# Layer 1's token factors moved from the residual into rotation tables, values' scale and gate rows; token sums that wait for their own half; indexer keys turned half by half

### What is the reference?

```
h = rmsnorm(x, norm_in[i])           # x * rsqrt(mean(x*x over features) + eps) * gain
...
# layer 1
q, k, v, qi, ki, wi, z = split(h @ w_in)
q, k, qi, ki = rope(q), rope(k), rope(qi), rope(ki)     # x1*cos - x2*sin, x2*cos + x1*sin
score = sum over heads of relu(qi . ki * IDX_DIM**-0.5) * wi * IDX_HEADS**-0.5, causal
idx = top_k(score, 256)              # then softmax attention over the selected keys
y = (o * silu(z)) @ w_out
x = x + y
gate = sigmoid(rmsnorm(x, ple_norm[i]) @ ple_w_gate[i])
x = x + (p[i] @ ple_w_proj[i]) * gate
```

### What does the change do?

The residual is no longer multiplied by the token factors ahead of layer 1: `x_norm` and `next_input` go, and `x_cut` cuts the raw units with the gain, half 0 two units at a time at gate jobs 12 to 15, half 1 right behind the first key job. The factors enter later. `tab` multiplies the sine and cosine tables of a half by them (two DVE instructions in place), the indexer weights get them in `key_back`, the values by the scale of the ACT copy out of PSUM. z of layer 1 is emptied as in layer 0: DVE times a factor row, then SiLU in place on ACT. The two rows are made by `row_out(half, "row")` into a new buffer `z_row`.

`sums(half)` waits for the last addition of its own half (`summed`). `diagonal` is a step of its own and is left out where no row is needed (twice in layer 1's tail). Several of these steps move: rows one job later in `wo_stage` and `gate0`, half 0's second sums from gate job 12 to 13, layer 1's `sums(1)` behind the first query job, the tail's `sums(0)` from the second gate job to the third. In the tail `p_split` also goes ahead of `x_cut`. The keys of half 0 are turned back ahead of the second key job, and the scores wait for the half that they need. The DMA scratch setting goes from 2048 to 1024.

```diff
@@ -256,7 +256,7 @@
-                proj(lay, i, job, ["zs"], {"zs": 1, "z_st%d" % slot: 1}, slot=slot, base=base,
+                proj(lay, i, job, ["zr"], {"zr": 1, "zs": 1, "z_st%d" % slot: 1}, slot=slot, base=base, rb=rows_at[job // 4],
@@ -518,7 +518,7 @@
-    add_at, cut_lo, sums_at = {}, {0: [], 1: []}, {}
+    add_at, cut_lo, sums_at, summed = {}, {0: [], 1: []}, {}, {}
@@ -527,42 +527,30 @@
-        add("sq_unit", {"xsq": 1, "xsum": 0 if first else 1}, n=n, half=half, first=first, slot=slot, ready=add_at[(half, n)])
+        s = add("sq_unit", {"xsq": 1, "xsum": 0 if first else 1}, n=n, half=half, first=first, slot=slot, ready=add_at[(half, n)])
+        summed[half] = s.after["xsum"]
     def sums(half):
-        s = add("sums", {"b_full": 1, "tok_ms": 1, "tok_rs": 1}, ring="B", jobs=1, freed=["tok_ms"], half=half, acc=now["xsum"])
-        add("dg", {"dg_hi": 1, "dg_lo": 1}, half=half, rs=s.after["tok_rs"])
+        s = add("sums", {"b_full": 1, "tok_ms": 1, "tok_rs": 1}, ring="B", jobs=1, freed=["tok_ms"], half=half, acc=summed[half])
-    def row_out(half):
-        s = add("rb", {"b_full": 1, "rb": 1}, ring="B", jobs=1, freed=["rb"], half=half, dg=now["dg_lo"])
+    def diagonal(half):
+        add("dg", {"dg_hi": 1, "dg_lo": 1}, half=half, rs=sums_at[half])
+
+    def row_out(half, dest):
+        s = add("rb", {"b_full": 1, "rb": 1}, ring="B", jobs=1, freed=["rb"], half=half, dest=dest, dg=now["dg_lo"])
-    def x_cut(half, units, gain, act_free, ready="xadd"):
+    def x_cut(half, units, gain, act_free):
-            s = add("x_cut", {"hi": 1, "lo": 1}, d=d, half=half, gain=GAINS[gain], act_free=act_free, name=ready,
-                    ready=xn_at[(half, d)] if ready == "xn" else add_at[(half, d)])
+            s = add("x_cut", {"hi": 1, "lo": 1}, d=d, half=half, gain=GAINS[gain], act_free=act_free,
+                    ready=add_at[(half, d)])
-
-    def x_norm(half, units, rb):
-
-        for d in units:
-            s = add("x_norm", {"xn": 1}, d=d, half=half, rb=rb, saved=saved[(half, d)])
-            xn_at[(half, d)] = s.after["xn"]
-
-    def next_input(half, units, rb, act_free):
-
-        x_norm(half, units[:2], rb)
-        for k, d in enumerate(units):
-            x_cut(half, [d], "in1", act_free, ready="xn")
-            x_norm(half, units[k + 2:k + 3], rb)
-
-    xn_at, saved = {}, {}
@@ -602,8 +590,10 @@
-            if k == 14 and lay == 0:
-                row_at[1] = row_out(1)
+                if lay == 0:
+                    diagonal(1)
+            if k == 15 and lay == 0:
+                row_at[1] = row_out(1, "gz")
@@ -645,8 +635,8 @@
-            if k in (14, 15):
-                next_input(0, list(range(4 * (k - 14), 4 * (k - 13))), row_at["next0"], end[0])
+            if k >= 12:
+                x_cut(0, range(2 * k - 24, 2 * k - 22), "in1", end[0])
@@ -654,16 +644,16 @@
-            saved[(half, n)] = add("save_x", {"x2_st": 1}, n=n, half=half, ready=q.after["xadd"]).after["x2_st"]
+            add("save_x", {"x2_st": 1}, n=n, half=half, ready=q.after["xadd"])
-            if k == 2:
-                row_at[0] = row_out(0)
-            if k == 12:
+                diagonal(0)
+            if k == 3:
+                row_at[0] = row_out(0, "gz")
+            if k == 13:
-            if k == 13:
-                row_at["next0"] = row_out(0)
+                diagonal(0)
@@ -688,18 +678,18 @@
-                    if i in (0, 1):
-                        x_cut(0, range(4 * i, 4 * i + 4), "ple1", last[0])
+                if j == 0 and i in (0, 1):
+                    x_cut(0, range(4 * i, 4 * i + 4), "ple1", last[0])
-                if j == 0 and i == 1:
+                if j == 0 and i == 2:
@@ -713,7 +703,7 @@
-    read_by["G"] = ("rb", now["rb"])
+    read_by["G"] = ("gr", now["gr"])
@@ -727,11 +717,14 @@
-                wide=keys > CW, t=t, h=h, keys=keys, q_ready=lo_at["kiT"], q_ld=qi_ready[t],
+                wide=keys > CW, t=t, h=h, keys=keys, q_ready=lo_at["kiT%d" % (t // 4)], q_ld=qi_ready[t],
-    fk = [key_job(1, 0, 0, parts=cut_lo[0]).after["fk"]]
-    sums(1)
+    fk = [key_job(1, 0, 0, parts=cut_lo[0], gz_free=now["gr"]).after["fk"]]
+    x_cut(1, range(KD), "in1", gate_end[1])
+
+    def scale_tables(half):
+        add("tab", None, half=half, cs=cs.after["cs_ld"], rs=sums_at[half])
@@ -747,28 +740,33 @@
-        rope_job(1, 2, t, slot, extra_inc={"st%d" % slot: 1, "vcopy": 1}, st_before=now["st%d" % slot], ring=ring)
+        rope_job(1, 2, t, slot, extra_inc={"st%d" % slot: 1, "vcopy": 1}, st_before=now["st%d" % slot], ring=ring,
+                 rs=sums_at[t // 4])
+    scale_tables(0)
-    rb = row_out(1)
-    read_by["G"] = ("rb", now["rb"])
-    next_input(1, list(range(KD)), rb, gate_end[1])
+    sums(1)
+    rots = [key_back(1, 0, fk[0], rs=sums_at[0]).after["rot"]]
-    fk.append(key_job(1, 0, 1, parts=cut_lo[1]).after["fk"])
-    rots = [key_back(1, job, fk[job]).after["rot"] for job in range(2)]
+    rows_at = [row_out(0, "row")]
+    diagonal(1)
+    fk.append(key_job(1, 0, 1, parts=cut_lo[1], gz_free=now["gr"]).after["fk"])
+    scale_tables(1)
+    lo_at["kiT0"] = key_split(1, 0, rots[0])
-    for job in range(2):
-        lo_at["kiT"] = key_split(1, job, rots[job])
+    rots.append(key_back(1, 1, fk[1], rs=sums_at[1]).after["rot"])
+    rows_at.append(row_out(1, "row"))
+    lo_at["kiT1"] = key_split(1, 1, rots[1])
@@ -964,6 +962,7 @@
+        z_row = sb("z_row", S)
@@ -1039,8 +1038,8 @@
-        def row_half(half):
-            return gz[:, half * CW:(half + 1) * CW]
+        def row_half(half, dest):
+            return (gz[:] if dest == "gz" else z_row[:])[:, half * CW:(half + 1) * CW]
@@ -1453,7 +1452,7 @@
                 elif k == "x_cut":
-                    act_e.wait_ge(sem[n["name"]], n["ready"])
+                    act_e.wait_ge(sem["xadd"], n["ready"])
@@ -1487,7 +1486,7 @@
-                    nc.scalar.activation(row_half(n["half"]), bank(s.banks[0]), ACT.Copy).then_inc(sem["rb"], 1)
+                    nc.scalar.activation(row_half(n["half"], n["dest"]), bank(s.banks[0]), ACT.Copy).then_inc(sem["rb"], 1)
@@ -1537,8 +1536,6 @@
-                elif k == "silu_room":
-                    act_e.wait_ge(sem["rot"], n["rot"])
@@ -1552,20 +1549,12 @@
-                        if n["lay"] == 0:
-                            at = gz[:, slot * CW:(slot + 1) * CW]
-                            act_e.wait_ge(sem["zr"], s.after["zr"])
-                            nc.scalar.activation(at, at, ACT.Silu).then_inc(sem["zs"], 1)
-                        else:
-                            act_e.wait_ge(sem["a_full"], s.after["a_full"])
-                            if n["base"] and n["job"] == 7:
-                                act_e.wait_ge(sem["found"], n["side_read"])
-                            elif s.before["z_st%d" % slot]:
-                                act_e.wait_ge(sem["z_st%d" % slot], s.before["z_st%d" % slot])
-                            nc.scalar.activation(gate_rows(s), bank(b), ACT.Silu).then_inc(sem["zs"], 1)
+                        at = gate_rows(s)
+                        act_e.wait_ge(sem["zr"], s.after["zr"])
+                        nc.scalar.activation(at, at, ACT.Silu).then_inc(sem["zs"], 1)
-                        act_e.wait_ge(sem["xn"], s.before["xn"])
+                        act_e.wait_ge(sem["gr"], n["gz_free"])
@@ -1594,8 +1583,10 @@
-                        c = n["slot"] * CW + 256
-                        nc.scalar.activation(p1[:, c:c + 256], bank(b)[:, 256:512], ACT.Copy).then_inc(sem["vcopy"], 1)
+                        act_e.wait_ge(sem["tok_rs"], n["rs"])
+                        c, t = n["slot"] * CW + 256, n["job"]
+                        nc.scalar.activation(p1[:, c:c + 256], bank(b)[:, 256:512], ACT.Copy,
+                                             scale=rs[:, t:t + 1]).then_inc(sem["vcopy"], 1)
@@ -1708,11 +1699,15 @@
-                elif k == "x_norm":
-                    u = x_unit(n["d"], n["half"])
-                    dve.wait_ge(sem["rb"], n["rb"])
-                    dve.wait_ge(sem["x2_st"], n["saved"])
-                    nc.vector.tensor_tensor(u, u, row_half(n["half"]), ALU.mult).then_inc(sem["xn"], 1)
+                elif k == "tab":
+                    dve.wait_ge(sem["cs_ld"], n["cs"])
+                    dve.wait_ge(sem["tok_rs"], n["rs"])
+                    t = 4 * n["half"]
+                    factor = rs[:, t:t + 4].unsqueeze(2).to_broadcast([P, 4, HALF])
+                    linked(nc.vector.tensor_tensor(sin_all[:, t:t + 4], sin_all[:, t:t + 4], factor, ALU.mult))
+                    linked(nc.vector.tensor_tensor(cos_all[:, t:t + 4], cos_all[:, t:t + 4], factor, ALU.mult))
+                elif k == "silu_room":
+                    dve.wait_ge(sem["rot"], n["rot"])
@@ -1782,12 +1777,16 @@
-                    if name == "z" and n["lay"] == 0:
+                    if name == "z":
-                        if s.before["z_st%d" % slot]:
```

(18 more changed lines are left out.)

### Where does the old version spend its time?

The page is one execution under the profiler, slowest core; times in us unless marked ns, Lnnn a source line. Parts: engine busy times, 40 slices in busy tenths (PEclk is TensorE's granted clock), DMA queues, the critical chain, the costliest instruction groups (busy, mean ns, idle before and its releaser), DMA issues.

```text
span 1323.9 us, 19397 instructions
## 1 busy us (share of the span) xinstructions
PE 1283.7 (97%) x6746; PEld 1095.2 (83%) x6746; DVE 818.6 (62%) x1602; ACT 598.0 (45%) x1181; POOL 502.6 (38%) x679
## 2 busy tenths in 40 slices
PE   9999999999999998999799999999999999999997
PEld 8888889999998876887578888888889998877885
DVE  7444555555557445436878899967887776344234
ACT  8422255544454123212335576686566664135222
POOL 1531045454548422233410334231356656422200
PEclk9999999999999998999999999999999999999999
DMA  5232522111202331232221233242222212431122
GB/s 206 74 122 70 146 90 76 48 57 49 71 30 92 120 104 56 80 88 63 73 80 47 81 105 96 88 135 91 94 81 81 73 48 67 133 104 37 52 64 88
DMA packets 94639, 111.16 MB, mean 84 GB/s; under 512 B 10192, under 2 KB 56528, under 8 KB 94544
## 3 DMA queue, kind: packets, MB, share of 16 engines
q1 hardware_dynamic: 94544, 109.92, 26.9%
HBM read 78.96 MB, written 27.79 MB: 81 GB/s over the span
## 4 chain that ended last, share of the span: by engine, by line
PE 87%; DVE 8%; ACT 3%; issue 2%; POOL 1%; POOLq 0%; DVEq 0%; ACTq 0%
PE psum L2039 25%; PE psum L2040 25%; PE psum L2041 25%; PE psum L2277 5%; PE psum L2261 3%; PE psum L2245 2%; DVE act_lo L1658 2%; DVE act_lo L1719 1%; PE psum L2103 1%; DVE xr L1715 1%; PE psum L2187 1%; PE psum L2085 1%; DVE p L1865 0%; DVE xr L1872 0%; PE psum L2069 0%
## 5 line engine op out<-in xcount | busy, mean ns | idle before, releaser
L2039 PE MATMUL psum<-act_hi,ring_lo 128*128 128x512 f32 x640 | 253.7, 396 | 1.0 <-DVE act_lo L1658 0.7
L2041 PE MATMUL psum<-act_hi,ring_hi 128*128 128x512 f32 x640 | 251.6, 393 | 0.0
L2040 PE MATMUL psum<-act_lo,ring_hi 128*128 128x512 f32 x640 | 251.3, 393 | 0.0
L1391 POOL CAST ring_hi<-raw 128x512 fp32r<-128x512 f32 x120 | 82.9, 691 | 387.5 <-DMA raw<-in_dsa_w_in 176.3
L2039 PE MATMUL psum<-ring_hi,act_lo 128*128 128x512 f32 x432 | 171.1, 396 | 0.0
L2040 PE MATMUL psum<-ring_lo,act_hi 128*128 128x512 f32 x432 | 170.2, 394 | 0.0
L2041 PE MATMUL psum<-ring_hi,act_hi 128*128 128x512 f32 x432 | 169.8, 393 | 0.0
L1394 POOL TENSOR_TENSOR ring_lo<-raw,ring_hi 128x512 fp32r<-128x512 f32 x120 | 160.8, 1340 | 9.7
L1658 DVE TENSOR_TENSOR act_lo<-psum,act_hi 128x512 fp32r<-128x512 f32 (+2 forms) x228 | 124.9, 574 | 58.8 <-ACT act_hi L1440 32.2
L2039 PEld LDWEIGHTS psum<-act_hi,ring_lo 128*128 128x128 f32 x640 | 121.7, 190 | 26.9 <-DVE act_lo L1658 1.6
L2041 PEld LDWEIGHTS psum<-act_hi,ring_hi 128*128 128x128 f32 x640 | 121.3, 190 | 25.7
(11 more groups left out here) (310 smaller groups left out, 2558.4 us busy)
## 6 DMA issues: line engine op xcount, KB each, us to landing
raw<-in_dsa_w_in SPq DMA_DIRECT2D x48, 256.0 KB, 3.0
gz<-z_scratch SPq DMA_DIRECT2D x16, 512.0 KB, 3.4
raw<-in_ple_w_gate SPq DMA_DIRECT2D x32, 256.0 KB, 3.1
raw<-in_mla_w_in SPq DMA_DIRECT2D x19, 256.0 KB, 2.9
xr<-in_x_t SPq DMA_DIRECT2D x16, 256.0 KB, 6.3
z_scratch<-gz SPq DMA_DIRECT2D x16, 256.0 KB, 2.0
raw<-in_mla_w_out SPq DMA_DIRECT2D x16, 256.0 KB, 3.0
p<-in_x_t SPq DMA_DIRECT2D x16, 256.0 KB, 3.0
```

The lines of the kernel that those rows point to most:

```text
L1391: last = nc.gpsimd.tensor_copy(dst, src[:, c0:c0 + cols])
L2039: nc.tensor.matmul(dst, lhs(1), rhs(0), start=start, stop=False)
L2040: nc.tensor.matmul(dst, lhs(0), rhs(1), start=False, stop=False)
L2041: return nc.tensor.matmul(dst, lhs(0), rhs(0), start=False, stop=stop)
```

### How fast was the old version?

| what | value |
|---|---|
| median of 3 runs | 1328.24 us (1327.49 to 1330.2) |
| the profiled execution's own time | 1325.68 us |
| its span in the trace | 1323.9 us |
| PE, DVE, ACT, POOL busy | 97%, 62%, 45%, 38% of the span |
| HBM traffic | 81 GB/s over the span |

### What was predicted before the run?

PE, busy 97% of the span, was taken as the bound, through its waits and low clock. Gains of 36.1 us less 20.0 lost gave -16.1: 1309.6 us profiled, 1312 median; forecast 1304 to 1320, wider range 1302 to 1325.

### Faster or slower?

The kernel now needs 1.8% less time.

The changed kernel takes 1303.95 us (median of 4 runs, 1303.2 to 1304.95). The kernel before, on the same chip, takes 1327.87 (4 runs, 1325.03 to 1330.2). The ratio is 0.982, with a 95% interval of 0.980 to 0.984: it is faster, by 23.9 us where 16.1 were forecast. That lies at the lower edge of the forecast's own 1304 to 1320 and inside the range of 1302 to 1325. The profiled execution took 1303.2 us with a span of 1301.4, so 22.5 us less span than before.

The account below looks back on a forecast made before the run.

Parts of the forecast that it names:

- The sums, 17.9: Four stalls outside layer 1's start, where the sums wait for additions of squares, were to vanish: 17.9 us gained.
- Layer 1's start, 17.2: First key job to first indexer score, 48.0 us, was to lose all waiting and low clock: 17.2 us gained.
- The tail, 1.0: In the tail, two products' wait for the split of p was to go by the new order: 1.0 us gained.
- The z rounds, 9.1: Search rounds with z jobs 1 to 7 each lengthen about 1.3 us by product and SiLU: 9.1 us lost.
- Behind the search, 8.9: Search's end to fifth selection: seven products in DVE's queue, 4.8 us, and splits of q, k, v delayed, 4.1 us.
- The clock behind the gap, 2: After PE's wait ahead of the second score block, matmuls start at the lower clock: 2 us lost.
- Products near 0.69: Each z product on DVE, with a PSUM operand, was to take about 0.69 us.
- the 35.3 of the upper bound: Loss in us if all 14 z products took as long as the slowest similar product, 1.78 us.
- rival C: Slower: z products make DVE the bound from job 1 to the attention; 1331 to 1340 us, chance 0.08.
- A: Gate hidden: DVE's slack and fewer conflicts keep the lateness below 11 us; 1292 to 1303 us, chance 0.12.
- B: Layer 1's start stalls move to key or query turns, half of 17.2 stays; 1321, up to 1328 us, chance 0.16.
- D: Sums wait as long for something else of their half; 1326 to 1331 us, chance 0.04.

Follow-up runs that it names:

- sums_own: Kernel before with one edit, the sums wait for the squares of their own half: 1314.01 us, ratio 0.990.
- rows_early: Changed kernel with layer 0's two rows issued one job earlier, right behind their diagonals, as in the kernel before: 1310.68 us.
- old_sums: Changed kernel with the sums again waiting for the newest square of either half: 1326.33 us.
- tail_old: Changed kernel with the last stage's old order: split of p behind the cuts, first half's sums one job earlier: 1305.84 us.
- z_silu_late: Changed kernel with only ScalarE's SiLU moved behind its counts of the next bit, the product left in place: 1295.21 us.
- keys_together: Changed kernel with turns, rotations and splits of both indexer key halves together behind the second key job: 1308.64 us.
- start_old: Changed kernel with half 0's cuts at the last two gate jobs and the second half's sums right behind the first key job: 1309.08 us.

### Why was the prediction right, and where it was off?

It was right on the sign, the two large terms and their mechanisms, and 8 us too cautious. Step by step:

- **The sums, 17.9.** All four waits went, and the three windows in layer 0 have a clock of 1.00. In the traces layer 0 gained 16.0 us for the 14.2 of its three windows, and undoing the edit costs 15.1 there, 4.1 in the last stage (for 3.7) and 20.7 in all. The windows rule (length less matmuls at 0.224 us) was a good price for each stall, slightly low. "I see nothing that is late in its place" held only because the change also moves the rows: sums_own shows the diagonal late in that place. I had booked this move as a remark on the first window; rows_early prices it at 6.7 us by the medians and 8.4 in layer 0's trace. So the full gain of this term rests on a move that the prediction counted for one window and not for its real weight, which is luck in part.
- **Layer 1's start, 17.2.** 16.4 in the traces, with no stall left; "about 31 us" was 31.6. I had named the vanished `x_norm` first. The runs show order to be most of it: the turns apart (5.1) and the sums a query job later (5.6).
- **The tail, 1.0.** The last stage gained 6.1 for 3.7 + 1.0. Of this the stall ahead of the sums is 4.1 (sums_own and old_sums) and the new order 1.1 (tail_old); 0.9 has no run.
- **The z rounds, 9.1.** 9.0 by the search's end with and without the factor. The seven rounds account for 8.9 of it, at 5.2 to 5.6 us each for "5.3"; besides, job 0's round ends 0.5 earlier and not later, and job 8's product, which the prediction had behind the search, adds 0.6 ahead of its end. The reason given, that the SiLU now waits for the DVE product, is the one that z_silu_late confirms; the sum of 0.69 and 0.63 is right because both stand in ACT's queue, one as a wait.
- **Behind the search, 8.9.** This is the term that was mis-sized: 5.3 (14.3 - 9.0). The idle time came as worked out: DVE idles 1.18, 1.18 and 1.64 us behind the splits' upper halves, 4.0 for 4.1. The products are 3.6 for 4.8, six and not seven, at 0.6 each from start to start. What I had not counted is that DVE's other work there got shorter by some 2.6 us. Two instructions make up most of it. A 128x6 step takes 1.17 us in the kernel without the factor and 0.17 in the changed one, and DVE's write of the 1024-wide selection takes 2.41 and 1.28. The first fence is the kernel without the factor, with GpSimd's work beside the two; the second is the changed kernel:

```profile
884.12 1.29 POOL L1393 TENSOR_TENSOR ring_lo<-raw,ring_hi 128x512 fp32r<-128x512 f32 x1
884.26 1.17 DVE L1967 TENSOR_SCALAR bits_u<-small 128x6 uint32<-128x6 f32 x1
...
898.47 2.41 DVE L1988 SCALAR_TENSOR_TENSOR xr<-cs,small,xr 128x1024 f32<-128x1024 f32 x1
898.51 1.29 POOL L1393 TENSOR_TENSOR ring_lo<-raw,ring_hi 128x512 fp32r<-128x512 f32 x1
```

```profile
893.25 0.17 DVE L1959 TENSOR_SCALAR bits_u<-small 128x6 uint32<-128x6 f32 x1
...
899.74 1.29 POOL L1393 TENSOR_TENSOR ring_lo<-raw,ring_hi 128x512 fp32r<-128x512 f32 x1
...
909.19 1.28 DVE L1980 SCALAR_TENSOR_TENSOR xr<-cs,small,xr 128x1024 f32<-128x1024 f32 x1
```

  In the three traces where both are long (this one, before, sums_own) GpSimd's split runs beside them: the short step ends within 0.03 us of it, and the write takes about as much longer as the split lasts. In the changed kernel the splits start at 899.74 and 911.26, beside other instructions. So the delay of the z products also moved this DVE work out of GpSimd's way. No run moved GpSimd's work alone, so this is what the traces agree on and not a test.
- **The clock behind the gap, 2.** 1.7 (16.0 - 14.3). The gap of "over 10 us" was two: 3.1 ahead of the first score block, 7.9 ahead of the second.
- **Products near 0.69.** All sixteen lie there, fifteen in this line and the last at 0.69 too, so the 35.3 of the upper bound and rival C were far away:

```profile
L1789 DVE TENSOR_TENSOR p<-psum,z_row x15: 681/691/692, 830.8 to 923.1; 128x512 f32<-128x512 f32 x15
```

  The Trainium skill, page "SBUF — State Buffer", section "SBUF: two separate sides", names the VectorE instructions that exclude GpSimd and are excluded by it: those with two SBUF inputs, or in a two-port mode. By that, a product with one operand in PSUM is left out. The narrow spread agrees with it: the product at 852.01, beside a GpSimd split that starts at 852.04, takes 0.69 as well.

Of the rivals, A's time (1292 to 1303) is a microsecond away from the result, but the lateness was 16 us and not below 11. Of its mechanism, the fewer conflicts are probably there (the 2.6 us above) and the slack is not. B and D are refuted by the waits that are gone. The forecast for the profiled execution was 1309.6 and it took 1303.2, 6.4 us less: 4.0 from z (20.0 forecast, 16.0 found), 1.8 from layer 0 and 1.4 from the last stage, less 0.8 by which the start fell short. The medians are 8 us apart since I had carried over the 2.6 us by which the kernel before stood above its profiled execution; the changed kernel's median is 0.75 above.

### What carries over to other kernels?

When a factor is moved from an input to an output, look at whose queue the new instruction heads: the product of 0.7 us was harmless on VectorE and cost ScalarE 1.3 us a round, because a dependent SiLU stood in front of work that could have started. Moving the SiLU alone behind that work brought 8 us of span, and the product with it 11, without taking anything away. And when a wait is shortened, price the next instruction of the same chain as well: a third to a half of the sums' gain in layer 0 would have stayed at the diagonal.

### What did the runs show of the hardware that was not expected?

In these runs a stall of TensorE cost 1.6 to 2.7 times its length, since the matmuls behind it run at 1.2 instead of 2.4 GHz for a while. The prediction had taken 1.4 to 2.3 us on top of 3.0 and 4.3. Layer 0's three of 2.2, 4.3 and 3.0 us put the first key job 15.1 us later (old_sums, 627.51). The short ones are dearer in proportion: two waits of 1.4 and 1.1 us made layer 1's start 5.1 us longer (keys_together), one of 2.1 us made it 5.6 longer (start_old), and two of 1.9 and 1.8 us cost 8.5 us by the first score (rows_early). A window of keys_together with its two waits shows it, 38 matmuls in 11 us at a mean granted clock of 0.84:

```profile
635.00:646.00 11.00, 8.27 (x38) 6.43 (x37) 7.27 (x23) 2.39 (x4) 0.26 (x1) 0.84 0.27 66
```

The table load of ScalarE ahead of the first SiLU, which the prediction could not place, is done before the wait for the product and is hidden behind it; the load of 1.28 us ends at 827.0 and the SiLU starts 4.5 us later:

```profile
825.73 1.28 ACT L1554 ACT_TABLE_LOAD   x1
831.55 0.63 ACT L1554 ACTIVATE p<-p 128x512 f32<-128x512 f32 x1 [4.54 <-DVE p L1789]
```
